# A two-block transformer kernel: the last three weight slabs before a block boundary taken token half by token half

**Profiler page.** How to read it: one execution, slowest core, us unless ns; L and a number is a source line. 1 busy time by engine, 2 the same in 40 slices (tenths; PEclk the granted TensorE clock), 3 DMA queues, 4 the chain that set the end, 5 groups by cost and what they waited for, 6 DMA issues and landing times.

```text
span 1305.2 us, 20923 instructions
## 1 busy us (share of the span) xinstructions
PE 1196.7 (92%) x8244; PEld 1006.2 (77%) x8244; DVE 465.2 (36%) x833; ACT 593.9 (46%) x869; POOL 906.7 (69%) x913
## 2 busy tenths in 40 slices
PE   2998999999898999998989889989979989999997
PEld 2898988786577888788968767767769977888785
DVE  6476446644443111004255654332234133111101
ACT  2464133236445454435444354554456444554532
POOL 0688335424395888785999983668869757888784
PEclk9999799999999999999999998999999999999998
DMA  8655223333554556564655442435646534555562
GB/s 327 199 153 171 57 61 112 99 98 98 156 166 147 184 186 184 175 189 113 184 156 138 136 133 81 123 103 182 191 128 185 170 97 146 180 187 182 170 200 82
DMA packets 182914, 196.74 MB, mean 151 GB/s; under 512 B 7416, under 2 KB 141856, under 8 KB 182688
## 3 DMA queue, kind: packets, MB, share of 16 engines
q1 hardware_dynamic: 178336, 186.62, 47.1%
q10 hardware_dynamic: 4480, 8.78, 2.1%
HBM read 194.31 MB, written 1.06 MB: 150 GB/s over the span
## 4 chain that ended last, share of the span: by engine, by line
PE 73%; POOL 9%; DVE 7%; issue 5%; ACT 4%; DMA 1%; POOLq 0%; ACTq 0%; SPq 0%; DVEq 0%
PE ps L632 20%; PE ps L634 19%; PE ps L633 19%; PE ps L629 13%; POOL wlo L2473 9%; PE ps L637 3%; DMA raw<-in_ada_w 1%; DVE hE L1737 1%; ACT whi L1216 1%; DVE gt L1737 1%; DVE x L1745 0%; ACT L1216 0%; DVE acc L1745 0%; DVE gab L1737 0%; ACT gt L1216 0%
## 5 line engine op out<-in xcount | busy, mean ns | idle before, releaser
L2473 POOL TENSOR_TENSOR wlo<-raw,whi 128x256 fp32r<-128x256 f32 (+1 forms) x904 | 901.2, 1030 | 381.8 <-ACT whi L1216 379.6
L1216 ACT ACTIVATE whi<-raw 128x1024 fp32r<-128x1024 f32 x325 | 341.3, 1056 | 318.8 <-PE ps L634 307.3
L632 PE MATMUL ps<-whi,hThi 128*128 128x512 f32 (+2 forms) x672 | 270.4, 402 | 10.7 <-POOL wlo L2473 5.2
L634 PE MATMUL ps<-whi,hTlo 128*128 128x512 f32 (+2 forms) x672 | 261.0, 388 | 0.0
L633 PE MATMUL ps<-wlo,hThi 128*128 128x512 f32 (+2 forms) x672 | 260.3, 387 | 0.0
L632 PE MATMUL ps<-hThi,whi 128*128 128x256 f32 x576 | 170.9, 297 | 11.0 <-issue 4.2
L633 PE MATMUL ps<-hTlo,whi 128*128 128x256 f32 x576 | 164.6, 286 | 0.0
L634 PE MATMUL ps<-hThi,wlo 128*128 128x256 f32 x576 | 164.5, 286 | 0.0
L632 PEld LDWEIGHTS ps<-whi,hThi 128*128 128x128 f32 x672 | 128.5, 191 | 43.3 <-issue 15.8
L634 PEld LDWEIGHTS ps<-whi,hTlo 128*128 128x128 f32 x672 | 128.4, 191 | 26.7
L633 PEld LDWEIGHTS ps<-wlo,hThi 128*128 128x128 f32 x672 | 128.7, 192 | 22.0
(11 more groups left out here) (362 smaller groups left out, 1556.6 us busy)
## 6 DMA issues: line engine op xcount, KB each, us to landing
raw<-in_w_in SPq DMA_DIRECT2D x121, 512.0 KB, 3.5
raw<-in_ffn_w_in SPq DMA_DIRECT2D x176, 256.0 KB, 3.0
raw<-in_ffn_w_down SPq DMA_DIRECT2D x44, 512.0 KB, 4.2
raw<-in_ada_w SPq DMA_DIRECT2D x24, 512.0 KB, 5.3
raw<-in_w_mkv SPq DMA_DIRECT2D x16, 512.0 KB, 3.7
raw<-in_w_o SPq DMA_DIRECT2D x8, 512.0 KB, 3.6
raw<-in_w_branch_a SPq DMA_DIRECT2D x8, 512.0 KB, 3.6
raw<-in_w_branch_b SPq DMA_DIRECT2D x8, 512.0 KB, 3.7
```

Source lines behind the costliest of these rows:

```text
L632: e.matmul(o, l[0], r[0], start=start, stop=False)
L634: return e.matmul(o, l[1], r[0], start=False, stop=stop)
L1216: return e.activation(o, i, f, **k)
L2473: p = e.tensor_tensor(wlo[c % NHL][:, o], raw[i % NRAW][:, o], whi[c % NHL][:, o], ALU.subtract)
```

**Timings so far.**

| what | value |
|---|---|
| median of 3 runs | 1311.58 us (1308.89 to 1313.55) |
| profiled execution | 1307.0 us, span 1305.2 us |
| TensorE matmul busy | 1196.7 us (92%) |
| GpSimd (POOL) busy | 906.7 us (69%) |
| ScalarE (ACT) busy | 593.9 us (46%) |
| VectorE (DVE) busy | 465.2 us (36%) |
| chain that ended last | PE 73%, POOL 9%, DVE 7%, issue 5%, ACT 4%, DMA 1% |
| TensorE's granted clock, mean | 0.98 of full speed |

**Computes.**

```python
def rmsnorm(x, g):
    return x * lax.rsqrt(jnp.mean(x * x, axis=-1, keepdims=True) + EPS) * g

def swiglu(h, w_in, w_down):
    gate, up = jnp.split(h @ w_in, 2, axis=-1)      # 1024 -> 2 x 2816 -> 1024
    return (jax.nn.silu(gate) * up) @ w_down

# first block, end
x = x + gate[:, None, :] * (merged @ w_o[l])
x = rms_norm(x, final_g)
# second block
x = x + 0.5 * rmsnorm(swiglu(rmsnorm(x, ffn1_pre_g), ffn1_w_in, ffn1_w_down), ffn1_post_g)
h = rmsnorm(x, mix_pre_g)
...                                                  # h @ w_in, HGRN-2 and Fox branches, gates -> y
x = x + rmsnorm(y @ w_out, mix_post_g)
x = x + rmsnorm(mem_cross_attention(rmsnorm(x, mem_pre_g), mem_n, w_mq, w_mkv, w_mo), mem_post_g)
x = x + 0.5 * rmsnorm(swiglu(rmsnorm(x, ffn2_pre_g), ffn2_w_in, ffn2_w_down), ffn2_post_g)
```

**Modification.** At three boundaries (behind `w_o`, behind the first feed-forward, behind the memory block's `w_mo`) the last three slabs are multiplied for tokens 0 to 127 first, then for tokens 128 to 255. The first and third get a "skew" (three units for t = 0, the post step of t = 0, three units for t = 1, the post step of t = 1), the second gets the tail that the second feed-forward has. Residual sums and norms are issued by token half, transposes wait per half, ScalarE's and GpSimd's look-ahead in the slabs is held back in a skew and after the tail, and the fillers go from 24, 30 and 20 to 10, 14 and 8.

```diff
-        self.last, self.keep = last, keep
+        self.last, self.keep, self.until = last, keep, None
...
+        if then:
+            units = [u for _, u in self.todo[-3:]]
+            for u in units:
+                u.until = units[-1].slab
+            self.todo[-3:] = [("skew", units, then)]
...
-        n = 22 if tag == "1" else 19
-        for k in range(n):
-            self.unit("down", down[k], "d" + tag, "post", (tag, k), "a", int(tag), kh=k, last=k == 21)
-        if tag == "2":
-            self.unit("tail", down[19], "d2", "post", (tag, 19), "a", 2, kh=19)
-            self.final_slab["a", 2] = down[21]
+        for k in range(19):
+            self.unit("down", down[k], "d" + tag, "post", (tag, k), "a", int(tag), kh=k, last=False)
+        self.unit("tail", down[19], "d" + tag, "post", (tag, 19), "a", int(tag), kh=19)
+        self.final_slab["a", int(tag)] = down[21]
...
-            tm(f"wo{n}", rows["w_o"], [(512 * n, 512)], "wo", n, gen=1)
+            tm(f"wo{n}", rows["w_o"], [(512 * n, 512)], "wo", n, gen=1, then=("xfinal",) if n else None)
...
-        do("busy", 24)
-        do("xfinal")
+        do("busy", 10)
...
-        for t in range(2):
-            do("post", "f1", t)
-        do("busy", 30)
+        do("busy", 14)
...
         for n in range(2):
-            tm(f"wmo{n}", rows["w_mo_2"], [(512 * n, 512)], "post", ("mem", n, "kb"), "oa", 3)
-        for t in range(2):
-            do("post", "mem", t)
+            tm(f"wmo{n}", rows["w_mo_2"], [(512 * n, 512)], "post", ("mem", n, "kb"), "oa", 3, then=("post", "mem") if n else None)
         do("load", "f2")
-        do("busy", 20)
+        do("busy", 8)
...
                 for half in range(4 if u.kind == "tail" else 2):
                     fill(now["pe"] + 0.4)
                     order.append(("unit", u, half))
+                    if u.kind == "tail" and half % 2 == 1:
+                        order.append(("post", "f" + u.arg[0], half // 2))
+                        if u.arg[0] == "1":
+                            order.append(("mixnorm", half // 2))
                     now["pe"] += {"gate": 0.3, "wi": 0.7, "tail": 2.05}.get(u.kind, 1.38)
+            elif what == "skew":
+                for t in range(2):
+                    for u in d[0]:
+                        fill(now["pe"] + 0.4)
+                        order.append(("unit", u, t))
+                        now["pe"] += 1.38
+                    order.append((*d[1], t))
             elif what == "start":
                 for c in d:
...
-                m.then_inc(S["mm"].tick(("acc", u.grp, t, n)), 1)
+                    if quarter == 3 and k < 21:
+                        m.then_inc(S["mm"].tick(("use", u.slab + k - 19)), 1)
+                m.then_inc(S["mm"].tick(("acc", u.grp, t, n), *([("use", u.slab + 2)] if quarter == 3 else [])), 1)
...
-            def norm_turn(name, src, *after):
-                for s, key in after:
-                    w.wait_ge(S[s], key)
+            def norm_turn(name, src, after):
                 lhs, gen = {"first": ("h", 0), "ffnnorm1": ("h", 2), "mix": ("h", 3), "memnorm": ("oa", 2), "mixend": ("h", 5),
                             "ffnnorm2": ("h", 6)}[name]
                 bs = [bank("side", (name, f), "lhs", (lhs, gen, 2 * f + 1, 1)) for f in range(4)]
                 for t in range(2):
+                    for s, key in after(t):
+                        w.wait_ge(S[s], key)
                     for f in range(8):
                         m = turned(bs[f // 2], f % 2 * 256 + t * 128, src[:, t, f * 128:f * 128 + 128])
...
+            def halves_of(name):
+                return lambda t: [("norm_a", (name, "x", t)), ("norm_v", (name, "x", t))]
...
-                if half == 0 and u.kind != "gate":
+                if u.until is not None and half == 0:
+                    round_slabs(min(place[u.slab] + NHL, place[u.until] + 1))
+                elif (half == 0 or u.until is not None) and u.kind != "gate":
                     round_slabs(place[u.slab] + NHL)
-                if u.kind == "tail" or (u.kind == "down" and u.last):
-                    for n in (range(2) if u.kind == "down" else [half % 2]):
-                        t = half if u.kind == "down" else half // 2
-                        w.wait_ge(S["mm"], ("acc", u.grp, t, n))
-                        square_out(PS[bank_of[u.grp, t, n]][:, :], (u.grp, t, n), t, n)
-                    if u.kind == "tail" and half % 2 == 1:
-                        post("f2", half // 2)
+                if u.kind == "tail":
+                    t, n = half // 2, half % 2
+                    w.wait_ge(S["mm"], ("acc", u.grp, t, n))
+                    square_out(PS[bank_of[u.grp, t, n]][:, :], (u.grp, t, n), t, n)
...
-                    for t in range(2):
-                        r = st[:, t:t + 1]
-                        w.wait_ge(S["ev_v"], ("sum", "x", 1, t))
-                        act(gab[:, 4 * t:4 * t + 4, :].rearrange("p f t -> p (f t)"), x[:, t, :], ACT.Square, accum_out=r).then_inc(
-                            S["post_a"].tick(), 1)
-                        w.wait_ge(S["post_a"])
-                        act(r, r, ACT.Sqrt, scale=1.0 / 1024, bias=C("eps", 0, 1)).then_inc(S["post_a"].tick(("x", t)), 1)
+                    t, = d
+                    r = st[:, t:t + 1]
+                    w.wait_ge(S["ev_v"], ("sum", "x", 1, t))
+                    act(gab[:, 4 * t:4 * t + 4, :].rearrange("p f t -> p (f t)"), x[:, t, :], ACT.Square, accum_out=r).then_inc(
+                        S["post_a"].tick(), 1)
+                    w.wait_ge(S["post_a"])
+                    act(r, r, ACT.Sqrt, scale=1.0 / 1024, bias=C("eps", 0, 1)).then_inc(S["post_a"].tick(("x", t)), 1)
+                elif what == "mixnorm":
+                    t, = d
+                    rstd("mix", x, t, tmv("i")[:, t, :], [("post_v", ("f1", t))])
+                    if t == 1:
+                        round_slabs(place[plan.final_slab["a", 1]] + NHL - 1)
+                    xn_half("mix", tmv("i"), x, t)
                 elif what == "mixstart":
-                    for t in range(2):
-                        rstd("mix", x, t, tmv("i")[:, t, :], [("post_v", ("f1", t))])
-                        xn_half("mix", tmv("i"), x, t)
                     for f in range(0, 8, 2):
...
             def unit(u, half):
                 if u.kind == "tail":
                     down_out(u, half // 2, half % 2)
-                    if half % 2 == 1:
-                        post("f2", half // 2)
-                elif u.kind == "down":
-                    for n in range(2 if u.last else 0):
-                        down_out(u, half, n)
                 elif u.last and u.ev in outs:
                     if u.kind == "tm":
...
-            def x_final():
-                for t in range(2):
-                    r = st[:, t:t + 1]
-                    w.wait_ge(S["final"], "g")
-                    w.wait_ge(S["post_a"], ("x", t))
-                    e.reciprocal(r, r).then_inc(S["post_v"].tick(), 1)
-                    w.wait_ge(S["post_v"])
-                    stt(x[:, t, :], x[:, t, :], r, za[:, :, :].rearrange("p f t -> p (f t)"), ALU.mult, ALU.mult).then_inc(
-                        S["post_v"].tick(("x", t)), 1)
+            def x_final(t):
+                r = st[:, t:t + 1]
+                w.wait_ge(S["final"], "g")
+                w.wait_ge(S["post_a"], ("x", t))
+                e.reciprocal(r, r).then_inc(S["post_v"].tick(), 1)
+                w.wait_ge(S["post_v"])
+                stt(x[:, t, :], x[:, t, :], r, za[:, :, :].rearrange("p f t -> p (f t)"), ALU.mult, ALU.mult).then_inc(
+                    S["post_v"].tick(("x", t)), 1)
+
+            def mix_norm(t):
+                xn_half("mix", tmv("i"), x, t)
 
             def mix_start():
-                for t in range(2):
-                    xn_half("mix", tmv("i"), x, t)
                 for f in range(0, 8, 2):
                     h_pair("mix", hT, f, "mix_pre_g_2", "h", 3)
...
-            whole |= {plan.final_slab["a", 2] - k for k in range(2)}
+            whole |= {plan.final_slab["a", g] - k for g in (1, 2) for k in range(2)}
...
-                    if d[1] == 0 and d[0].kind != "gate":
-                        remainders(place[d[0].slab] + NHL)
+                    u, half = d
+                    if u.until is not None and half == 0:
+                        remainders(min(place[u.slab] + NHL, place[u.until] + 1))
+                    elif (half == 0 or u.until is not None) and u.kind != "gate":
+                        remainders(place[u.slab] + NHL)
                 elif what == "hfirst":
```

More of the change, by code:

```diff
@@ L183, in fm, with tm @@
         return i
-    def tm(self, grp, w, cols, ev, arg, lhs="h", gen=0, nk=8):
+    def tm(self, grp, w, cols, ev, arg, lhs="h", gen=0, nk=8, then=None):
         for kh in range(nk // 2):
@@ L775, in norm_turn @@
                 m.then_inc(S["norm_pe"].tick((name, "turn")), 1)
+            def halves_of(name):
```

(15 more changed lines are left out.)

**After the run.** The kernel now needs 0.88% more time.

The changed kernel is slower: 1320.26 us median (1319.71 to 1322.99) against 1310.31 us of the kernel before (four executions each), ratio 1.0088, 95% interval 1.0065 to 1.0111. The profiled execution has a span of 1318.5 us where that of before has 1305.2; that one was among the quick executions of its kernel, so the spans differ by more (13.3 us) than the medians (9.95 us).

A forecast was written before the change was run, and what follows sets the result against it. TensorE was taken to wait at the turns for norms and for GpSimd's slab remainders. Turns of +1.3, +0.8 and about +6 us summed to +8, less 1 for transposes elsewhere, giving 1318 us, range 1309 to 1325.

The forecast's parts named there:

- The stall: Last three slabs ahead of each turn: w_o's last slab ready no sooner, 2.6 us lost; 2.4 memory block, 2.2 behind ffn1.
- The gain: At the turns, half the sums, squares and transposes hidden: about 2 us at w_o and memory block, 2.7 behind ffn1.
- the whole of these turns: First and third turn, behind w_o and w_mo: stall and gain about cancel, leaving +1.3 and +0.8 us.
- Behind the feed-forward: Turn behind ffn1: chain stays near 12 us, next block's second slab some 3.5 us late; with the stall about +6.
- The remainder: Next block's second slab behind ffn1: its remainder comes near +7.5 us, where TensorE wants it at +3.
- the sum: All three turns together: +8 us, less 1 for transposes started by halves elsewhere; slower, chance 0.66.
- a credit of 1 us: At norms outside the three turns: transposes started by halves take 1 us off the total.

**Why the prediction was right.**

**The main cause.** The change makes TensorE want weight slabs (128x1024 values each) sooner than ScalarE and GpSimd can split them, and this costs more than the hidden norms give. Comparing when the same matmul starts before and after, the three boundaries ("turns") lost 12.8 us. The last three slabs ahead of them cost 7.9 us and the first slabs behind the first feed-forward 4.0 us; 1.7 us came back from hidden norms, and 2.5 us went to a lower clock. With VectorE making the late remainders (1.2 us each in place of GpSimd's 2.35) the turns lost 5.0 us less and the time fell from 1320.26 to 1313.55 us; with two slabs rounded ahead of the feed-forward's turn in place of one, 4.0 us less, 1316.97 us. With both the kernel took 1309.24 us, and the loss against the kernel before fell from 0.88% to 0.13% (interval -0.10 to 0.36%).

**The stall.** Predicted was that the first token half wants all three slabs at once while only three buffers for split slabs exist and GpSimd has no pause, so that the last slab starts when it did before: 2.6 us lost behind `w_o`, 2.2 behind the feed-forward, 2.4 behind `w_mo`. Measured: 2.6, 2.6 and 2.7. The argument was read from the trace before, where GpSimd had no pause up to the end of that stretch and the other tail showed a 2.14 us wait; so these sizes are not luck. Of the two, buffers and GpSimd, it was GpSimd's pace that counted: with VectorE subtracting and the same three buffers the stall was gone behind `w_o` and `w_mo` (-0.1 us each).

**GpSimd.** It is the slower engine for this subtraction: 2.35 us against VectorE's 1.21 to 1.23. The Trainium skill, GPSIMD Engine Reference, section 4.1 Engine selection, puts GpSimd at about half VectorE's speed for elementwise work with two inputs; the trace agrees.

**The gain.** Predicted was about 2 us hidden at the first and third turn, partly given back because GpSimd's work for the next block runs beside VectorE's chain: 1.3 and 1.6 us left by its sums. Measured: 0.8 and 1.2 us from the end of the products to the next block. The second half's sum behind `w_o` took 2.13 us beside GpSimd where the first half's took 0.69 without it, and the last residual behind `w_mo` 2.77 against 1.28. The Trainium skill, GPSIMD Engine Reference, section 8 Key points, names contention with VectorE instructions that read two SBUF inputs; these two rows agree. It is not new with the change: before, the first half's sum behind `w_o` took 2.71 us while GpSimd worked, and the change moved the slow sum to the second half. Forecast for the whole of these turns was +1.3 and +0.8 us, measured +3.4 and +2.5; the smaller gain is a part of that, the clock, below, most of the rest.

**Behind the feed-forward.** Predicted was a chain as long as before, since the norm of tokens 0 to 127 stands ahead of the squares of tokens 128 to 255 in the order, and a second slab of the next block 3.5 us late: about +6 us in all. Measured: a chain of 12.2 us against 12.0, first slabs 4.0 us late, +6.9 us in all. The remainder was forecast at +7.5 us and wanted at +3, which is 4.5 and not 3.5; the prediction does not say where the other 1 us goes. With this turn alone put back the time fell from 1320.26 to 1311.8 us, about 0.58% of the 0.88%.

**What the sum had wrong.** The cost of the clock was left out. Behind each turn the granted clock is at half, 1.2 GHz, after TensorE idled 3.46, 4.87 and 2.43 us between the two halves' transposes; before, with more fillers, it stayed at 2.4 GHz there. This cost 1.6 us behind `w_o` and 0.9 us behind `w_mo`: with fillers between the halves the clock stayed up there and these two losses were gone. Behind the feed-forward it cost nothing of its own while the second slab was late: with those fillers TensorE only waited 3.87 us for that slab in place of 2.31. That kernel as a whole took 1320.81 us against 1320.26, since in its trace the clock fell in other places instead, 0.72 in two windows where it had been 1.00. With the supply mended, fillers took the kernel from 1309.24 to 1306.17 us, ratio 0.9976 to the kernel before (interval 0.9957 to 0.9996): only then do the hidden norms show as a gain.

The other term, a credit of 1 us for transposes that start by halves elsewhere, is there in part: 0.8 us at the norm of the memory rows. It does not show in the total, since the matmuls fall back by 1.3 us some 12 us later, at a granted clock of 0.66.

So the kernel was forecast at 1318 us and took 1320.3. The direction and the two causes, late slabs ahead of the turns and behind the feed-forward, came as said. That the time is so near is in part luck: the forecast was +7 us on 1311.6 us, and the measured rise is 9.95 us by the medians and 13.3 us between the two traces. Of the 4.7 us that the turns lost beyond the forecast for them (12.8 against 8.1), the clock makes up 2.5.

**What to carry to other kernels.**

An order that takes several weight slabs for one half of the tokens first asks for those slabs in half the time. Before hiding a norm that way, look whether the engine that prepares slabs has any pause just ahead of the turn, and whether another engine could take the late ones: here VectorE's 1.2 us in place of GpSimd's 2.35 removed the stall at two of three turns without another buffer. When a look-ahead is cut to make room at a turn, count when the second slab of the next block will be ready, not only the first. Mend the supply before the clock: fillers gained nothing in total while a slab was late, and about 3 us once it was not. That the late slab is the whole reason is not shown, since the clock also fell in other places of the filled kernel.

**What was unexpected of the hardware.**

The granted clock fell to half behind every one of the three turns although fillers and transposes still stood in each gap: after idle stretches of 3.46, 4.87 and 2.43 us inside it. In the kernel before, no idle stretch in these gaps was above 1.7 us, and the clock stayed at 1.00. With the stretches filled it stayed at 1.00 through 407.5 to 416 us behind `w_o`. With the same fillers and a mended supply it was 0.83, 0.86 and 0.79 in windows of 8 to 12 us around the three turns, against 0.66, 0.57 and 0.62 without them: filling did not hold it each time. And with fillers in the turns alone it fell to 0.72 in two windows away from them, where it had been 1.00.

Execution times of one kernel went with the clock: with VectorE making the late remainders, ten of them ran from 1306.33 us at a mean granted clock of 0.976 to 1318.31 us at 0.966. What sets the difference is not shown.
